# Two of five weight batches widened to sixteen units in a mixture-of-experts encoder

## The chip, the cores and the metric

The kernel runs on one core of a Trainium2 chip. The metric is device time in microseconds (us) from start to end of the program. A core has TensorE (PE, matmuls), VectorE (DVE), ScalarE (ACT), GpSimd (POOL), and SyncE (SP), which here issues transfers from the chip's memory. They run side by side and meet at semaphores.

## The reference, cut to what matters

Two groups of tokens (prompt: 256, sample: 1024) go through one encoder layer with shared weights. The part that takes most of the time is the last, sixteen experts, each of which takes 1/8 of the tokens of a group (32 of the prompt, 128 of the sample):

```python
def expert_choice_moe(x, w_router, w_gate, w_up, w_down):
    aff = jax.nn.softmax((xt @ w_router).astype(jnp.float32), axis=-1)
    gates, idx = lax.top_k(aff.T, cap)
    xs = xt[idx]
    def expert(args):
        xe, wg, wu, wd = args
        return (jax.nn.silu(xe @ wg) * (xe @ wu)) @ wd
    ys = lax.map(expert, (xs, w_gate, w_up, w_down))
    ys = ys * gates[..., None].astype(ys.dtype)
    out = jnp.zeros_like(xt).at[idx.reshape(-1)].add(ys.reshape(-1, D))
```

All is float32; a token has 1024 columns, and the inner width of an expert is 2816.

## The kernel before

**Units.** The weights of an expert are cut into 66 units of 128 x 1024 numbers (512 KB): 44 of gate and up, which alternate, and 22 of down. The inner width is cut into six slices (`CHUNKS`, numbered 0 to 5): units 0 to 7 make slice 0, 8 to 15 slice 1, 16 to 23 slice 2, 24 to 31 slice 3, 32 to 39 slice 4, 40 to 43 the half-wide slice 5.

**The road of a unit.** SP loads it into one of `RING` = 20 places (`raw_units`, line 578). ACT copies it to a shortened form, its high half (`unit_high`, line 1256), DVE subtracts that from the unit for the low half (line 1316), and both lie in one of `SPLIT` = 6 places (`w_parts`). TensorE multiplies the 128 sample rows in three products, high by high, low by high and high by low: 6 matmuls of 512 columns a gate or up unit (lines 913 to 915), 6 a down unit (line 956). ACT may shorten unit n only when TensorE has finished unit n - 6.

**The short rows.** The 32 prompt rows are multiplied by the unshortened units, straight from the ring, with four 128 x 32 column tiles of TensorE side by side (gate and up at line 932, down at line 969). They aren't done unit by unit but in batches: after the unit that ends a batch, TensorE does the short products of all units of that batch in one row. `BATCH_ENDS` (line 60) lists the ends. Only at the end of a batch are its places in the ring given back (semaphore `raw_used`), so that SP, which issues its loads in order, waits ahead of the first load that goes into a place of the next batch:

```python
for n in range(RING, EXPERTS * UNITS):
    e, u = divmod(n - RING, UNITS)
    if u in FIRST_OF_BATCH:
        sp.wait_ge(s_raw, e * NB + FIRST_OF_BATCH[u] + 1)
    sp.dma_start(unit_dst(n), unit_src(n // UNITS, n % UNITS))
```

**A slice's end.** When a slice is complete, ACT takes the silu of its gate for sample rows (`silu`, line 1203, with unit end + 6) and DVE multiplies by up (`hidden`, unit end + 7). For the short rows, `silu_short` (line 1210) stands on ACT right behind the shortening of unit (batch end + 6), and `hidden_short` (line 1653) on DVE right behind the low half of that same unit. Later TensorE turns the inner rows of the slice, sample and short rows at once, by transposes (`hidden_transposes`, line 938); it does so after the unit that `TURN_AT` names, slice by slice, and waits there for both `hidden` and `hidden_short` of the slice. Six units later ACT copies the turned rows (`hidden_high`, line 1217), with the seventh DVE makes their low half (`hidden_low`, line 1660). The PSUM banks of the slice are free only then: there are three pairs of banks, so slice 3 starts (unit 24) after `hidden_low` of slice 0, slice 4 (unit 32) after that of slice 1, slice 5 (unit 40) after that of slice 2. `gate_up` waits for it (line 905).

Thus the order of each engine is written out by hand, as a walk over units 0 to 65 with extra steps hung on unit numbers. An engine that waits in a step holds up all its later steps.

Of the kernel before, what the change touches and what calls it, by code (L numbers as in the profile page):

```python
# [56 lines left out]

BATCH_ENDS = [11, 23, 35, 43, 55, 65]  # L60
NB = len(BATCH_ENDS)
FIRST_OF_BATCH = {end - (end - ([-1] + BATCH_ENDS)[i]) + 1: i for i, end in enumerate(BATCH_ENDS)}
CHUNK_END = [8 * c + 7 for c in range(NC - 1)] + [GU_UNITS - 1]

SHORT_BATCH = [min(i for i, b in enumerate(BATCH_ENDS) if b >= end) for end in CHUNK_END]

TURN_AT = [19, 27, 31, 39, 47, 51]
XS_TURN_AT = 55

LAST_SHORT_AT = 60  # L70
# [24 lines left out]
def build(nc, a, outs):  # L95
# [10 lines left out]
    with ExitStack() as ctx:  # L106
# [475 lines left out]
        def _(pe):  # L582
# [335 lines left out]
            def short_gate_up(e, end):  # L918

                first = BATCH_ENDS[BATCH_ENDS.index(end) - 1] + 1 if end != BATCH_ENDS[0] else 0  # L920
                if first == 0:
# [16 lines left out]
            def hidden_transposes(e, c):  # L938
                C, n = e * NC + c, CHUNKS[c][1]
                gate_bank, up_bank = pair(e, c)  # L940
                pe.wait_ge(s_mul, C + 1)
                pe.wait_ge(s_mul_p, C + 1)
                for i in range(n // P):
                    nc.tensor.transpose(psum[:, gate_bank, i * P:(i + 1) * P], hid[:, c % 2, i * P:(i + 1) * P], ident)  # L944
                nc.tensor.transpose(psum[0:n // 4, up_bank, 0:P], hid_p[:, c % 2, 0:n // 4], ident).then_inc(s_hT, 1)

            def down(e, f):
                slot = (e * UNITS + GU_UNITS + f) % SPLIT
                if f % 4 == 0:
                    pe.wait_ge(s_hid, e * NC + f // 4 + 1)  # L950
                if f == 0:
                    pe.wait_ge(s_hid, e * NC + NC - 2)
                    pe.wait_ge(s_hp, e * NC + NC - 2)
                for h_part, w_part in ((HI, HI), (HI, LO), (LO, HI)):
                    for half in range(2):
                        last = nc.tensor.matmul(psum[:, pair(e, NC)[half], :], h_parts[:, h_part, f, :],  # L956
                                                w_parts[:, w_part, slot, half * 512:half * 512 + 512],
                                                start=f == 0 and (h_part, w_part) == (HI, HI), stop=f == FT - 1 and h_part == LO)
                last.then_inc(s_unit, 1)

            def short_down(e, end):

                first = BATCH_ENDS[BATCH_ENDS.index(end) - 1] + 1 - GU_UNITS
                if first == 0:
                    pe.wait_ge(s_mul_p, e * NC + NC - 1)
                pe.wait_ge(s_hp, e * NC + (end - GU_UNITS) // 4 + 1)
                for f in range(first, end - GU_UNITS + 1):
                    for g in range(4):
                        last = nc.tensor.matmul(psum[32 * g:32 * g + 32, short_bank(e, NC), 0:QUARTER], h_short[:, f, :],  # L969
                                                raw[:, (e * UNITS + GU_UNITS + f) % RING, g * QUARTER:(g + 1) * QUARTER],  # L970
                                                start=f == 0, stop=f == FT - 1)
                last.then_inc(s_raw, 1)

            for e in range(EXPERTS):
                pe.wait_ge(s_xsL, 2 * e + 1)
                for u in range(UNITS):
# [5 lines left out]
                    else:  # L982
                        down(e, u - GU_UNITS)
                    if u in TURN_AT:
                        hidden_transposes(e, TURN_AT.index(u))
                    if u == XS_TURN_AT and e < EXPERTS - 1:
# [4 lines left out]
                    if e == EXPERTS - 1 and u == LAST_SHORT_AT:  # L991
                        for n in range(EXPERTS * UNITS - (UNITS - 1 - u), EXPERTS * UNITS):
                            pe.wait_ge(s_unit_in[n % RING], 16 * (n // RING + 1))
                        short_down(e, UNITS - 1)
                    elif u in BATCH_ENDS and (e, u) != (EXPERTS - 1, UNITS - 1):
                        (short_gate_up if u < GU_UNITS else short_down)(e, u)
# [3 lines left out]
        def _(act):  # L1000
# [209 lines left out]
            def silu_short(e, c):  # L1210
                n4 = CHUNKS[c][1] // 4
                act.wait_ge(s_raw, e * NB + SHORT_BATCH[c] + 1)
                if e * NC + c >= 2:
                    act.wait_ge(s_mul_p, e * NC + c - 1)
                nc.scalar.activation(sg_p[:, c % 2, 0:n4], psum[:, short_bank(e, c), 0:n4], ACT.Silu).then_inc(s_silu_p, 1)  # L1215

            def hidden_high(e, c):
                f0, nf = CHUNKS[c][0] // P, CHUNKS[c][1] // P
                gate_bank, up_bank = pair(e, c)
                act.wait_ge(s_hT, e * NC + c + 1)  # L1220
                nc.scalar.copy(h_parts[:, HI, f0:f0 + nf, :], psum[:, gate_bank, 0:nf * P].rearrange("p (f s) -> p f s", s=P)).then_inc(s_hh, 1)
                if nf == 4:
                    nc.scalar.copy(h_short[:, f0:f0 + 4, :],
                                   psum[:, up_bank, 0:P].rearrange("p (f s) -> p f s", s=CAP_P)).then_inc(s_hp, 1)
                else:

                    quarters = psum[0:64, up_bank, 0:P].rearrange("p (f i s) -> p f i s", i=2, s=CAP_P)
                    nc.scalar.copy(h_short[0:64, f0:f0 + 2, :], quarters[:, :, 0, :])
                    nc.scalar.copy(h_short[64:P, f0:f0 + 2, :], quarters[:, :, 1, :]).then_inc(s_hp, 1)
# [36 lines left out]
            for e in range(EXPERTS):  # L1266
                for u in range(UNITS):
# [4 lines left out]
                    for c in range(NC):  # L1272
                        if u == BATCH_ENDS[SHORT_BATCH[c]] + 6:
                            silu_short(e, c)
                    if u - 6 in TURN_AT:
                        hidden_high(e, TURN_AT.index(u - 6))
                    if u == 5 and e:
# [13 lines left out]
        def _(dve):  # L1291
# [361 lines left out]
            def hidden_short(e, c):  # L1653
                n4 = CHUNKS[c][1] // 4
                dve.wait_ge(s_silu_p, e * NC + c + 1)
                if e * NC + c >= 2:
                    dve.wait_ge(s_hT, e * NC + c - 1)
                nc.vector.tensor_tensor(hid_p[:, c % 2, 0:n4], sg_p[:, c % 2, 0:n4], psum[:, short_bank(e, c), n4:2 * n4], ALU.mult).then_inc(s_mul_p, 1)  # L1658

            def hidden_low(e, c):  # L1660
                f0, nf = CHUNKS[c][0] // P, CHUNKS[c][1] // P
                dve.wait_ge(s_hh, e * NC + c + 1)
                low(h_parts[:, LO, f0:f0 + nf, :], psum[:, pair(e, c)[0], 0:nf * P].rearrange("p (f s) -> p f s", s=P),
                    h_parts[:, HI, f0:f0 + nf, :]).then_inc(s_hid, 1)
# [19 lines left out]
            for e in range(EXPERTS):  # L1684
                for u in range(UNITS):
# [7 lines left out]
                    for c in range(NC):  # L1693
                        if u == BATCH_ENDS[SHORT_BATCH[c]] + 6:
                            hidden_short(e, c)
                    if u - 7 in TURN_AT:
                        hidden_low(e, TURN_AT.index(u - 7))
                    if u == XS_TURN_AT + 8 and e < EXPERTS - 1:
# [172 lines left out]
```

## Time and profile before

| | us |
|---|---|
| median of three runs | 2724.23 (2723.8 to 2725.75) |
| the profiled execution, its own time | 2723.64 |
| its span in the trace | 2721.8 |
| TensorE busy in the span | 2634.6 (97%) |
| VectorE busy | 1797.0 (66%) |
| ScalarE busy | 1549.6 (57%) |

The experts take from about 690 us to the end. A view called the timeline lists instructions in order of time, like ones merged with their count; the start is counted from the start of the span. What stands in brackets at the end of a row is the idle time of the engine before it and what ended it. The view of transfers gives the time from a transfer's issue to its landing. The view of stretches gives for each stretch the busy time and the number of instructions of each engine, the granted clock of TensorE (1.00 is 2.4 GHz, 0.50 is 1.2 GHz) and what the transfers took.

### The profile page before, as it was taken

What the parts mean: (1) busy time and instruction counts of PE and PEld (TensorE: products, weight loads), DVE (VectorE), ACT (ScalarE), POOL (GpSimd) and SP (SyncE); (2) the same over time, 40 slices, a digit from 0 to 9 for tenths busy, and PEclk for the clock granted to TensorE, in tenths of its full rate; (3) what the DMA queues carried; (4) which work ended last, traced back from release to release, by engine and by line L of the source; (5) the groups of instructions that cost most, each with busy time, mean ns of one, the idle gap of its engine ahead of it and who ended that gap; (6) DMA issues with size and microseconds to landing.
All of it is one profiled execution on the core that took longest, in us unless ns stands there. A gap on an engine that the chain in (4) does not pass through costs nothing.

```text
span 2721.8 us, 49717 instructions
## 1 busy us (share of the span) xinstructions
PE 2634.6 (97%) x20698; PEld 2064.4 (76%) x20698; DVE 1797.0 (66%) x2183; ACT 1549.6 (57%) x2001; POOL 227.5 (8%) x217
## 2 busy tenths in 40 slices
PE   8999999995899999999999999999999999999997
PEld 8898777784677777777777777777777777777765
DVE  4331366657777677667766776776676767767788
ACT  3102477621666666666656666666666666666663
POOL 0100132000000000000000010000000000000044
PEclk9999999997899999999999999999999999999998
DMA  5000234233678788878768797888788687878895
GB/s 187 32 32 21 76 91 115 92 124 147 237 283 306 274 285 299 305 270 318 275 253 305 283 315 268 284 300 297 276 320 281 257 293 282 313 272 285 298 338 213
DMA packets 299003, 646.50 MB, mean 238 GB/s; under 512 B 22899, under 2 KB 72499, under 8 KB 298739
## 3 DMA queue, kind: packets, MB, share of 16 engines
q1 hardware_dynamic: 288124, 610.95, 62.2%
q0 software_dynamic: 9024, 26.87, 3.6%
q10 hardware_dynamic: 1632, 5.51, 0.5%
q8 instruction: 164, 2.69, 0.4%
q14 instruction: 59, 0.48, 0.0%
HBM read 607.34 MB, written 26.28 MB: 233 GB/s over the span
## 4 chain that ended last, share of the span: by engine, by line
PE 93%; DVE 4%; issue 1%; ACT 1%; DMA 0%; POOL 0%; ACTq 0%; SPq 0%; DVEq 0%; POOLq 0%
PE banks L956 17%; PE banks L602 14%; PE banks L913 12%; PE banks L914 12%; PE banks L915 12%; PE banks L932 11%; PE banks L969 5%; PE banks L763 2%; PE banks L729 2%; DVE w_parts L1316 2%; PE banks L944 1%; PE banks L701 1%; PE banks L707 1%; PE banks L883 0%; ACT probs L1085 0%
## 5 line engine op out<-in xcount | busy, mean ns | idle before, releaser
L1316 DVE TENSOR_TENSOR w_parts<-raw_units,w_parts 128x1024 fp32r<-128x1024 f32 x1056 | 1272.7, 1227 | 445.2 <-ACT w_parts L1260 409.3
L1260 ACT CAST w_parts<-raw_units 128x1024 fp32r<-128x1024 f32 x1056 | 1106.2, 1056 | 538.1 <-PE banks L915 255.2
L913 PE MATMUL banks<-w_parts,xs_parts 128*128 128x512 f32 x1408 | 562.2, 399 | 4.4 <-DVE w_parts L1316 4.1
L914 PE MATMUL banks<-w_parts,xs_parts 128*128 128x512 f32 x1408 | 550.0, 391 | 0.0
L915 PE MATMUL banks<-w_parts,xs_parts 128*128 128x512 f32 x1408 | 549.8, 390 | 0.0
L956 PE MATMUL banks<-w_parts,h_parts 128*128 128x512 f32 x2112 | 498.3, 393 | 0.8 <-DVE w_parts L1316 0.8
L956 PEld LDWEIGHTS banks<-w_parts,h_parts 128*128 128x128 f32 x2112 | 391.4, 188 | 90.9 <-issue 10.0
L913 PEld LDWEIGHTS banks<-w_parts,xs_parts 128*128 128x128 f32 x1408 | 264.8, 188 | 82.7 <-issue 25.9
L932 PE MATMUL banks<-raw_units,xs_short 128*32 128x256 f32 (+1 forms) x6144 | 317.5, 362 | 0.0
L915 PEld LDWEIGHTS banks<-w_parts,xs_parts 128*128 128x128 f32 x1408 | 264.7, 188 | 56.8
L914 PEld LDWEIGHTS banks<-w_parts,xs_parts 128*128 128x128 f32 x1408 | 265.0, 188 | 51.2
L932 PEld LDWEIGHTS banks<-raw_units,xs_short 128*32 128x32 f32 x6144 | 188.4, 110 | 124.2 <-issue 22.5
L1805 POOL DMA_INDIRECT acc_rows<-ys,idx x15 | 31.2, 2077 | 1687.8 <-ACT ys_prompt L1242 1687.8
L602 PE MATMUL banks<-x_parts,win_parts 128*128 128x512 f32 (+1 forms) x864 | 165.7, 354 | 0.0
L602 PEld LDWEIGHTS banks<-x_parts,win_parts 128*128 128x128 f32 x864 | 142.8, 189 | 22.7
L969 PE MATMUL banks<-raw_units,h_short 128*32 128x256 f32 x2816 | 158.6, 380 | 0.0
L969 PEld LDWEIGHTS banks<-raw_units,h_short 128*32 128x32 f32 x2816 | 88.2, 110 | 63.5 <-issue 8.5
L1215 ACT ACTIVATE silu_gate_short<-banks 128x128 f32<-128x128 f32 x96 | 22.3, 267 | 191.7 <-PE banks L932 191.7
L1391 DVE CUSTOM_DVE_ANT_0 scored<-banks,relT 128x1024 f32<-128x1024 f32 (+1 forms) x80 | 81.9, 1061 | 57.2 <-PE banks L707 36.1
L602 PE MATMUL banks<-win_parts,x_parts 128*128 128x256 f32 x960 | 117.5, 284 | 0.0
L602 PEld LDWEIGHTS banks<-win_parts,x_parts 128*128 128x128 f32 x960 | 115.7, 192 | 0.2 <-issue 0.2
L1658 DVE TENSOR_TENSOR hidden_short<-silu_gate_short,banks 128x128 f32<-128x128 f32 x96 | 23.6, 274 | 118.5 <-ACT silu_gate_short L1215 118.5
(216 smaller groups left out, 2080.2 us busy)
## 6 DMA issues: line engine op xcount, KB each, us to landing
raw_units<-in_w_gate SPq DMA_DIRECT2D x352, 512.0 KB, 8.9
raw_units<-in_w_up SPq DMA_DIRECT2D x352, 512.0 KB, 9.6
raw_units<-in_w_down SPq DMA_DIRECT2D x352, 512.0 KB, 8.0
win_raw<-in_w_in SPq DMA_DIRECT2D x10, 1024.0 KB, 5.3
relT<-rel_bias SPq DMA_DIRECT2D x8, 960.0 KB, 4.6
x_rows<-x SPq DMA_DIRECT2D x10, 512.0 KB, 2.6
acc_rows<-ax SPq DMA_DIRECT2D x10, 512.0 KB, 2.8
fin<-acc_rows POOLq DMA_DIRECT2D x10, 512.0 KB, 7.3
```

The costliest lines, as they stand in the source:

```text
L602: last = nc.tensor.matmul(out, w_of(wp), x_of(xp), start=first and n == 0, stop=last_one and n == 2)
L729: last = nc.tensor.transpose(psum[:, b + k // 4, k % 4 * P:(k % 4 + 1) * P], probs[n % 4][:, k * P:(k + 1) * P], ident)
L763: last = nc.tensor.matmul(psum[HD * i:HD * i + HD, bank, 0:P], v_rows[:, S_TILE + k, h * HD:(h + 1) * HD], probsT[tiles[i] % 4][:, k, :], ...
L913: nc.tensor.matmul(out, xs_parts[:, HI, k, :], w_hi, start=k == 0, stop=False)
L914: nc.tensor.matmul(out, xs_parts[:, LO, k, :], w_hi, start=False, stop=False)
L915: last = nc.tensor.matmul(out, xs_parts[:, HI, k, :], w_lo, start=False, stop=k == KT - 1)
L932: last = nc.tensor.matmul(psum[32 * g:32 * g + 32, short_bank(e, c), 0:n // 2].rearrange("p (j f) -> p j f", j=2), xs_short[:, k, e % 4 * ...
L956: last = nc.tensor.matmul(psum[:, pair(e, NC)[half], :], h_parts[:, h_part, f, :], w_parts[:, w_part, slot, half * 512:half * 512 + 512], ...
L969: last = nc.tensor.matmul(psum[32 * g:32 * g + 32, short_bank(e, NC), 0:QUARTER], h_short[:, f, :], raw[:, (e * UNITS + GU_UNITS + f) % RI ...
L1260: nc.scalar.copy(w_parts[:, HI, n % SPLIT, :], raw[:, n % RING, :]).then_inc(s_hi, 1)
L1316: return nc.vector.tensor_tensor(out, whole, high.bitcast(F32), ALU.subtract)
L1391: return nc.vector.tensor_tensor_reduce(out=scored[:, n % 2, cols], in0=src, in1=relT[h % 2][:, lo:hi + 1][:, ::-1], scale=1.0, scalar=3e3 ...
```

## The change

```diff
-BATCH_ENDS = [11, 23, 35, 43, 55, 65]
+BATCH_ENDS = [15, 31, 43, 54, 65]
-TURN_AT = [19, 27, 31, 39, 47, 51]
+TURN_AT = [19, 27, 35, 39, 47, 51]
```

The batches of an expert had 12, 12, 12, 8, 12 and 10 units; they have 16, 16, 12, 11 and 11. Slice 2 is turned after unit 35 in place of unit 31. Everything hung on `BATCH_ENDS` moves with it: SP's waits, `silu_short` and `hidden_short`.

On VectorE, in the first expert (L1316 is the low half of a unit or, where it writes `h_parts`, `hidden_low`; L1651 is `hidden`, L1658 `hidden_short`), the rows from the start of unit 5 to the second `hidden_low` were:

```order
L1316 TENSOR_TENSOR w_parts<-raw_units,w_parts 128x1024 x10
L1651 TENSOR_TENSOR hidden<-silu_gate,banks 128x512
L1316 TENSOR_TENSOR w_parts<-raw_units,w_parts 128x1024 x3
L1658 TENSOR_TENSOR hidden_short<-silu_gate_short,banks 128x128
L1316 TENSOR_TENSOR w_parts<-raw_units,w_parts 128x1024 x5
L1651 TENSOR_TENSOR hidden<-silu_gate,banks 128x512
L1316 TENSOR_TENSOR w_parts<-raw_units,w_parts 128x1024 x4
L1316 TENSOR_TENSOR h_parts<-banks,h_parts 128x512
L1316 TENSOR_TENSOR w_parts<-raw_units,w_parts 128x1024 x3
L1658 TENSOR_TENSOR hidden_short<-silu_gate_short,banks 128x128 x2
```

and are:

```order
L1316 TENSOR_TENSOR w_parts<-raw_units,w_parts 128x1024 x10
L1651 TENSOR_TENSOR hidden<-silu_gate,banks 128x512
L1316 TENSOR_TENSOR w_parts<-raw_units,w_parts 128x1024 x7
L1658 TENSOR_TENSOR hidden_short<-silu_gate_short,banks 128x128 x2
L1316 TENSOR_TENSOR w_parts<-raw_units,w_parts 128x1024
L1651 TENSOR_TENSOR hidden<-silu_gate,banks 128x512
L1316 TENSOR_TENSOR w_parts<-raw_units,w_parts 128x1024 x4
L1316 TENSOR_TENSOR h_parts<-banks,h_parts 128x512
```

The first `hidden_short` stood behind the low half of unit 17 and stands behind that of unit 21, beside the one of slice 1; the turn that reads it is after unit 19 in both kernels.

On SyncE, the loads of units 42 to 65 of the first expert (the last two gate and up loads and the down units) were:

```order
L578 DMA raw_units<-in_w_gate 128x4x256
L578 DMA raw_units<-in_w_up 128x4x256
L578 DMA raw_units<-in_w_down 128x1024 [waits raw_used]
L578 DMA raw_units<-in_w_down 128x1024 x11
L578 DMA raw_units<-in_w_down 128x1024 [waits raw_used]
L578 DMA raw_units<-in_w_down 128x1024 x7
L578 DMA raw_units<-in_w_down 128x1024 [waits raw_used]
```

and are:

```order
L578 DMA raw_units<-in_w_gate 128x4x256
L578 DMA raw_units<-in_w_up 128x4x256
L578 DMA raw_units<-in_w_down 128x1024 x8
L578 DMA raw_units<-in_w_down 128x1024 [waits raw_used]
L578 DMA raw_units<-in_w_down 128x1024 x11
L578 DMA raw_units<-in_w_down 128x1024 [waits raw_used]
```

The waits stood ahead of units 20, 32, 44, 56 and 64 and stand ahead of units 20, 36, 52 and 64. The load of unit 20 is let go by the batch that ends at unit 11 before, at unit 15 after; that of unit 36 by the batch that ends at unit 31 after.

## Rows read from the trace of the kernel before

**Rows 1.** The page: the span, and busy time, share and instructions of TensorE.

```profile
span 2721.8 us, 49717 instructions
PE 2634.6 (97%) x20698; PEld 2064.4 (76%) x20698; DVE 1797.0 (66%) x2183; ACT 1549.6 (57%) x2001; POOL 227.5 (8%) x217
```

**Rows 2.** The view of stretches: almost all of the sixteen experts, columns by the heading.

```profile
core 0: us, PE busy (x) PEld busy (x) DVE busy (x) ACT busy (x) POOL busy (x), PEclk, DMA share, GB/s
697.00:2620.00 1923.00, 1922.63 (x15268) 1463.39 (x15267) 1356.57 (x1334) 1227.50 (x1487) 108.09 (x64) 1.00 0.81 290
```

**Rows 3.** Timeline of TensorE, fourteenth expert, round the batch after unit 23.

```profile
2360.08 0.39 PE L915 MATMUL banks<-w_parts,xs_parts 128*128 128x512 f32 x1
2360.40 5.39 PE L932 MATMUL banks<-raw_units,xs_short 128*32 128x256 f32 x96
2365.72 0.50 PE L913 MATMUL banks<-w_parts,xs_parts 128*128 128x512 f32 x1
...
2371.29 0.60 PE L944 MATMUL banks<-ident,hidden 128*128 128x128 f32 x4
...
2371.76 0.47 PE L913 MATMUL banks<-w_parts,xs_parts 128*128 128x512 f32 x1
```

**Rows 4.** Timeline of TensorE, last expert: a batch of ten units.

```profile
2691.20 4.52 PE L969 MATMUL banks<-raw_units,h_short 128*32 128x256 f32 x80
```

**Rows 5.** Timeline of SyncE: three loads behind the batch of rows 3.

```profile
2365.85 0.37 SPq L578 DMA_DIRECT2D raw_units<-in_w_gate  x1
2366.26 0.47 SPq L578 DMA_DIRECT2D raw_units<-in_w_up  x1
...
2367.80 0.67 SPq L578 DMA_DIRECT2D raw_units<-in_w_gate  x1
```

**Rows 6.** Transfers: first two of these loads, last column us from issue to landing.

```profile
raw_units<-in_w_gate SPq DMA_DIRECT2D x1, 512.0 KB, 3.9
raw_units<-in_w_up SPq DMA_DIRECT2D x1, 512.0 KB, 4.8
```

**Rows 7.** Transfers: the fifth of these loads.

```profile
raw_units<-in_w_gate SPq DMA_DIRECT2D x1, 512.0 KB, 8.5
```

**Rows 8.** Transfers: the second load behind the last expert's first batch.

```profile
raw_units<-in_w_up SPq DMA_DIRECT2D x1, 512.0 KB, 7.7
```

**Rows 9.** Timeline of ScalarE, same place as rows 3.

```profile
2373.49 1.05 ACT L1260 CAST w_parts<-raw_units 128x1024 fp32r<-128x1024 f32 x1 [0.24 <-PE banks L915]
2374.96 1.05 ACT L1260 CAST w_parts<-raw_units 128x1024 fp32r<-128x1024 f32 x1 [0.42 <-DMA raw_units<-in_w_up]
...
2377.66 1.06 ACT L1260 CAST w_parts<-raw_units 128x1024 fp32r<-128x1024 f32 x1 [0.29 <-DMA raw_units<-in_w_up]
2378.62 0.59 ACT L1208 ACTIVATE silu_gate<-banks 128x512 f32<-128x512 f32 x1
```

**Rows 10.** Timeline of VectorE, same place.

```profile
2366.16 0.48 DVE L1658 TENSOR_TENSOR hidden_short<-silu_gate_short,banks 128x128 f32<-128x128 f32 x2 [3.29 <-ACT silu_gate_short L1215]
2368.55 1.23 DVE L1316 TENSOR_TENSOR w_parts<-raw_units,w_parts 128x1024 fp32r<-128x1024 f32 x1 [1.90 <-ACT w_parts L1260]
2369.69 0.68 DVE L1651 TENSOR_TENSOR hidden<-silu_gate,banks 128x512 f32<-128x512 f32 x1
2370.29 3.58 DVE L1316 TENSOR_TENSOR w_parts<-raw_units,w_parts 128x1024 fp32r<-128x1024 f32 x3
2374.57 1.23 DVE L1316 TENSOR_TENSOR w_parts<-raw_units,w_parts 128x1024 fp32r<-128x1024 f32 x1 [0.71 <-ACT w_parts L1260]
```

**Rows 11.** Timelines of TensorE and VectorE, last expert: unit 32 starts late.

```profile
2631.99 0.47 PE L913 MATMUL banks<-w_parts,xs_parts 128*128 128x512 f32 x1 [4.07 <-DVE w_parts L1316]
2631.21 0.68 DVE L1316 TENSOR_TENSOR h_parts<-banks,h_parts 128x512 fp32r<-128x512 f32 x1
```

**Rows 12.** Stretches: the four us behind that wait, columns as in rows 2.

```profile
2632.00:2636.00 4.00, 4.00 (x11) 3.13 (x12) 3.96 (x6) 1.91 (x4) 2.47 (x2) 0.57 1.05 390
```

**Rows 13.** Timeline of TensorE: a wait in the attention stage.

```profile
319.35 0.73 PE L701 MATMUL banks<-k_high,q_parts 128*128 128x512 f32 x2 [2.09 <-DVE nmx L1391]
```

**Rows 14.** Stretches: four us round the end of that wait, columns as in rows 2.

```profile
319.00:323.00 4.00, 3.37 (x22) 2.43 (x23) 3.94 (x8) 2.93 (x5) 1.76 (x3) 1.00 1.06 285
```

## The prediction, as it was recorded before the run

> **What bounds the kernel now.** I read the page first: the span is 2721.8 us and TensorE is busy for 2634.6 of it [rows 1]. An average hides the stages, so next the view of stretches over the experts: of 1923.00 us TensorE is busy for 1922.63, at clock 1.00 [rows 2]. The experts are one unbroken row of matmuls. Two things follow. Taking anything off TensorE's own row there gives its whole length back, and any wait put into it costs its whole length, since nothing behind it has slack to take it up. All the engines that feed TensorE are hidden now; the question is whether they still are.
>
> Why they are: at the end of a batch the ring still holds loaded units that TensorE hasn't used, 20 less the batch's length: 8 behind a batch of 12. All steps within the next 8 units then run on loaded weights. Behind a batch of 16 it is 4.
>
> **Part one, what is taken away.** There is one batch fewer in each of 16 experts; the short matmuls themselves are the same. What goes is the fixed cost of a switch into a batch and back. Twelve units take 5.39 us [rows 3] and ten 4.52 [rows 4], thus 0.435 us a unit. From the last wide matmul ahead of a batch to the first behind it there are 2365.72 - 2360.08 = 5.64 us [rows 3], of which 12 x 0.435 = 5.22 are the units and 0.23 the wide matmul's own share (four units, 24 matmuls, take 2371.29 - 2365.72 = 5.57). That leaves 0.19 us, and the first wide matmul behind is slower than the rest (0.50 against 0.39, as is the one behind a turn, 0.47 [rows 3]), so up to 0.35 in all. I take 0.3: 16 x 0.3 = **-5 us** (bounds -3 to -6).
>
> **Part two, the turn now waits for a load.** This is the main term. The first batch ends with unit 15, and slice 0 is turned after unit 19. The turn needs `hidden_short` of slice 0, and that stands on DVE behind the low half of unit 21. Unit 21 goes into a place that only the batch of units 0 to 15 gives back. So the turn waits for a transfer issued after the batch: the second one. Before, the same step lay behind unit 17, long since loaded. I count from the end of the batch, 2360.40 + 5.39 = 2365.79 in rows 3:
> - TensorE comes to a turn that stands four units behind a batch at 2371.29 - 2365.79 = **5.50** [rows 3]. That row is slice 1's turn, which in the kernel before is as near to its batch as this, but with the units loaded.
> - The second load is issued at 2366.26, or 0.47 [rows 5], and lands 4.8 later [rows 6]: 5.27. ACT starts its cast as soon as it has landed, DVE's low half starts 2374.57 - 2373.49 = 1.08 behind the cast [rows 9, 10], the next DVE step 2369.69 - 2368.55 = 1.14 behind that [rows 10]. That makes 7.49. The silu and the short silu on ACT come within that time (the silu starts 2378.62 - 2377.66 = 0.96 behind the cast and takes 0.59 [rows 9]). `hidden_short` takes 0.48 for two [rows 10], 0.27 for the first, and TensorE starts 0.10 behind a DVE step that it waits for (2631.99 against 2631.21 + 0.68 [rows 11]). Together **7.88**.
>
> The turn waits 7.88 - 5.50 = 2.4 us. The second batch of 16 ends with unit 31, and slice 2 is turned after unit 35, with its `hidden_short` behind unit 37, again the second load: the same 2.4 us. The move of that turn from 31 to 35 costs nothing by itself; at 31 it would have stood ahead of the batch that it needs.
>
> The Trainium skill's page "DMA: Bandwidth & Descriptors", section "Anatomy of one DMA", fits a transfer as about 2.0 us plus its bytes at 436 GB/s; it is a rule that speaks against this change, since it puts a fixed time on each first load. For 512 KB that is an estimate of 3.2 us against the 3.9 of rows 6, and by it each turn would wait some 0.7 us less and the time be some 22 us lower; the page fits GpSimd's path, these loads are SP's, and I go by the rows.
>
> **Part three, slices 3 and 5 wait for their banks.** What a stall releases must be followed on. The turn ends late, and DVE is behind. Unit 24 (slice 3) may start only after `hidden_low` of slice 0, which stands on DVE behind the low half of unit 26. Before, a batch of short matmuls lay between the turn and unit 24; now nothing does. TensorE starts unit 20 at 7.88 + 0.47 (the turn, 2371.76 - 2371.29 [rows 3]) = 8.35 and comes to unit 24 at 8.35 + 5.57 = **13.92**. DVE, from 7.49: two short steps 0.48, the low half of unit 22 1.14, `hidden` of slice 1 0.60 (2370.29 - 2369.69), four low halves at 3.58 / 3 = 1.19 [rows 10], `hidden_low` 0.68 and 0.10 to TensorE [rows 11]: **15.25**, a wait of 1.3. The other bound is the load of unit 26, the seventh: the fifth is issued 2.01 behind the batch [rows 5] and lands 8.5 later [rows 7], two more follow 1.35 apart (casts let go by transfers, 2377.66 - 2374.96 = 2.70 for two [rows 9]): 13.2, then 1.08 + 1.14 + 0.68 + 0.10 = 16.2, a wait of 2.3. I take 1.6, nearer to DVE's chain, since the fifth load of these rows had itself come late by the pace of 1.35. In the second half unit 40 (slice 5) needs `hidden_low` of slice 2 behind unit 42, as many steps on; but slice 3's turn lies between, which brings TensorE 0.47 later: 0.8 to 1.8, I take 1.1. This sort of wait is no fancy: the trace has one, the 4.07 us ahead of unit 32 in the last expert, where DVE has the final norm to do as well. The row names the low halves, but the step that ends just before is `hidden_low` on the same line [rows 11].
>
> The batches of 12, 11 and 11 units leave 8 and 9 units loaded, and their turns or waits fall within these: nothing.
>
> **Sum.** An expert: 2.4 + 1.6 + 2.4 + 1.1 = 7.5 us; 16 x 7.5 = 120. In the last expert the second load behind the first batch takes 7.7 in place of 4.8 [rows 8] because of the final norm's own transfers: +3 (0 to +8, and a part of the 4.07 may merge with it). The profiled execution took 2723.64, 1.8 more than its span, and lies 0.6 under the median, which I neglect. 2723.6 - 5 + 120 + 3 = **2842 us**. Bounds: with waits of 2.4, 1.15, 2.4 and 0.7 (DVE's low halves at 1.14) 106 - 6 = +100, or 2824; with 2.8, 2.3, 2.8 and 1.8 (a load half a us late) 155 - 3 + 8 = +160, or 2884.
>
> **Rivals.**
> - *The turn waits alone.* If DVE and the loads catch up by units 24 and 40, part three is nothing: 2723.6 - 5 + 16 x 4.8 = 2795 us. Against it: DVE's chain of steps alone is 1.3 us late. 12%.
> - *The clock falls.* Behind the 4.07 us wait the granted clock of the next 4 us is 0.57 [rows 12], partly at 1.2 GHz: 0.43 x 4 = 1.7 us lost. If each of the 32 turn waits did that, 55 us more: 2897. Against it: a wait of 2.09 us in the attention stage was followed by 1.00 [rows 13, 14], and TensorE would be idle for about 2.2 here, nearer to that. 12%. [...]
> - *The loads come in time, not slower.* If the second load landed within 5.50 - 2.61 = 2.89 us of the batch's end, no turn would wait, and the saved switches alone were left: 2719 us. From that point on the change gains. Against it: 5.27, and even the first load takes 3.9 [rows 6]. 3%.
>
> **How the numbers follow.** The forecast has 73%, the rivals 12, 12 and 3. The predicted time is the forecast's, 2842. The range goes from the first rival to just over the upper bound, 2793 to 2885, and leaves out the clock and the gain. A measurement of this kernel can tell about 0.2% (5.4 us) from no change; the last rival lies at that edge, so 1% faster, 3% the same, 96% slower.
>
> **What would show it.** In the trace after: waits of TensorE at line 944 for `hidden_short`, two an expert, about 2.4 us each; waits at lines 913 to 915, two an expert, of 1 to 2 us, ended by DVE line 1316; batches of 16 units of about 7.15 us at line 932 and one batch fewer; the clock still at 1.00 through the experts. Were there no wait at line 944, part two would be wrong and with it all; waits at line 913 alone would mean that the loads hold up TensorE in another way.

## The result, and the profile after

The changed kernel takes 2856.53 us (median of 4 runs, 2852.7 to 2858.18), the one before in the same runs 2724.62: a ratio of 1.0482, with a 95% interval of 1.0464 to 1.0500. The forecast was 2842 us with a range of 2793 to 2885: slower by 118 us, where it is 132.

The page of the profile after, parts 1 and 2 (against rows 1; the last line is TensorE's granted clock in 40 slices of the span):

```profile
span 2856.4 us, 49717 instructions
PE 2670.4 (93%) x20698; PEld 2086.1 (73%) x20698; DVE 1790.6 (63%) x2183; ACT 1533.9 (54%) x2001; POOL 227.7 (8%) x217
...
PEclk9999999996999999999999999999999999999998
```

The same instructions, a span 134.6 us longer, and TensorE's share down from 97% to 93%. Its waits, from the view of waits (engine, line, what it waited for: us in total, times, the longest):

```profile
PE banks L944 <- DVE hidden_short L1658: 74.7, 32, 3.7
...
PE banks L913 <- DVE h_parts L1316: 16.4, 10, 2.9
PE banks L913 <- DVE w_parts L1316: 11.1, 10, 3.0
```

Thirty-two waits at the turn, two an expert, stand where there was one of 0.3 us. The waits at line 913 are, all but three short ones, those for banks: both rows name the one line on which DVE makes low halves, `hidden_low` among them. In the kernel before TensorE stood idle for less than 0.4 us in all from 697 to 2620 us [rows 2].

One of these places in full, third expert. TensorE's timeline (the batch, the turn, unit 24, the next batch):

```profile
984.23 7.11 PE L932 MATMUL banks<-raw_units,xs_short 128*32 128x256 f32 x128
...
999.18 0.63 PE L944 MATMUL banks<-ident,hidden 128*128 128x128 f32 x4 [2.18 <-DVE hidden_short L1658]
...
1006.57 0.47 PE L913 MATMUL banks<-w_parts,xs_parts 128*128 128x512 f32 x1 [1.19 <-DVE w_parts L1316]
...
1018.26 7.11 PE L932 MATMUL banks<-raw_units,xs_short 128*32 128x256 f32 x128
```

and what it hung on, SyncE's second load, ScalarE's casts of units 20 and 21, VectorE's steps:

```profile
991.82 0.47 SPq L578 DMA_DIRECT2D raw_units<-in_w_up  x1
```

```profile
995.17 1.05 ACT L1260 CAST w_parts<-raw_units 128x1024 fp32r<-128x1024 f32 x1 [8.74 <-DMA raw_units<-in_w_gate]
996.53 1.05 ACT L1260 CAST w_parts<-raw_units 128x1024 fp32r<-128x1024 f32 x1 [0.32 <-DMA raw_units<-in_w_up]
```

```profile
996.25 2.59 DVE L1316 TENSOR_TENSOR w_parts<-raw_units,w_parts 128x1024 fp32r<-128x1024 f32 x2 [8.57 <-ACT w_parts L1260]
998.76 0.48 DVE L1658 TENSOR_TENSOR hidden_short<-silu_gate_short,banks 128x128 f32<-128x128 f32 x2
...
1001.12 4.75 DVE L1316 TENSOR_TENSOR w_parts<-raw_units,w_parts 128x1024 fp32r<-128x1024 f32 x4
1005.78 0.68 DVE L1316 TENSOR_TENSOR h_parts<-banks,h_parts 128x512 fp32r<-128x512 f32 x1
```

ScalarE stood idle for 8.74 us: it had shortened all that was loaded, and the ring held no further unit to shorten. The batch ends at 984.23 + 7.11 = 991.34. From there the turn starts at 7.84 us, worked out beforehand as 7.88; unit 24 at 15.23, worked out as 15.25 by DVE's chain.

**The slow clock.** What the forecast held unlikely came to pass in part. The second expert has the same wait at the turn, 2.21 us, and then this, on TensorE's timeline and in the view of stretches (columns as in rows 2; the four us behind the turn of the second and of the third expert):

```profile
851.80 7.11 PE L932 MATMUL banks<-raw_units,xs_short 128*32 128x256 f32 x128
...
866.79 0.63 PE L944 MATMUL banks<-ident,hidden 128*128 128x128 f32 x4 [2.21 <-DVE hidden_short L1658]
...
886.00 7.11 PE L932 MATMUL banks<-raw_units,xs_short 128*32 128x256 f32 x128
```

```profile
866.80:870.80 4.00, 4.00 (x14) 3.25 (x15) 3.86 (x5) 3.38 (x5) 0.00 (x0) 0.59 1.05 386
999.20:1003.20 4.00, 4.00 (x21) 3.40 (x22) 3.86 (x5) 3.39 (x5) 0.00 (x0) 1.00 1.05 387
697.00:2800.00 2103.00, 1999.32 (x15596) 1515.71 (x15594) 1394.42 (x1387) 1241.00 (x1523) 127.24 (x82) 0.98 0.76 272
```

The granted clock is 0.59 behind the one and 1.00 behind the other, and 14 matmuls pass where 21 could. It fell to its lower level, 1.2 GHz, behind 17 of the 32 turns, and behind three of the waits for banks; one of these slow stretches is twice as long as the others and counts as two below. But behind the 17 turns there is mostly no wait at unit 24 or 40: TensorE comes there 1.7 us later by itself. From the end of the batch to the start of the next it is 886.00 - 858.91 = 27.09 us with the slow clock and 1018.26 - 991.34 = 26.92 without. The slow clock and the wait for banks take each other's place.

The account of the 134.6 us: an idle time shown is 0.16 less than the delay, since a matmul's end is drawn 0.39 behind its start while the next would follow after 0.23.

| term | forecast | measured |
|---|---|---|
| 32 waits at the turn | 77 | 74.7 + 32 x 0.16 = 80 |
| waits for banks | 43 | 27.5 + 20 x 0.16 = 31, less 4 that were there before |
| slow clock | none | 21 times 1.7 = 36, less 2 that were there before |
| last expert, beyond the above | 3 | in the rows above |
| 16 switches less | -5 | -5, not seen apart |
| together | 118 | 136 |

### The profile page after: what moved, and what is told of

Its sections match the earlier page's. It is cut to its first block, busy times and chain, and to the rows that moved or that the text cites. A ratio compares the mean times of both kernels' runs of the same rounds, so it can differ in the third digit from the quotient of the medians.

```text
span 2856.4 us, 49717 instructions
## 1 busy us (share of the span) xinstructions
PE 2670.4 (93%) x20698; PEld 2086.1 (73%) x20698; DVE 1790.6 (63%) x2183; ACT 1533.9 (54%) x2001; POOL 227.7 (8%) x217
## 4 chain that ended last, share of the span: by engine, by line
PE 80%; DMA 7%; DVE 6%; issue 3%; ACT 2%; SPq 1%; POOL 0%; ACTq 0%; DVEq 0%; POOLq 0%
PE banks L956 16%; PE banks L602 14%; PE banks L932 11%; PE banks L913 9%; PE banks L914 8%; PE banks L915 8%; DMA raw_units<-in_w_up 7%; PE banks L969 5%; DVE w_parts L1316 3%; PE banks L763 2%; PE banks L729 2%; SPq L578 1%; ACT w_parts L1260 1%; PE banks L944 1%; PE banks L701 1%
## 5 line engine op out<-in xcount | busy, mean ns | idle before, releaser
L1316 DVE TENSOR_TENSOR w_parts<-raw_units,w_parts 128x1024 fp32r<-128x1024 f32 x1056 | 1269.2, 1225 | 686.2 <-ACT w_parts L1260 657.5
L913 PE MATMUL banks<-w_parts,xs_parts 128*128 128x512 f32 x1408 | 573.8, 408 | 29.0 <-DVE h_parts L1316 16.4
L914 PE MATMUL banks<-w_parts,xs_parts 128*128 128x512 f32 x1408 | 560.4, 398 | 0.0
L915 PE MATMUL banks<-w_parts,xs_parts 128*128 128x512 f32 x1408 | 559.2, 397 | 0.0
L913 PEld LDWEIGHTS banks<-w_parts,xs_parts 128*128 128x128 f32 x1408 | 271.8, 193 | 110.0 <-DVE w_parts L1316 36.5
L915 PEld LDWEIGHTS banks<-w_parts,xs_parts 128*128 128x128 f32 x1408 | 271.5, 193 | 59.6
L914 PEld LDWEIGHTS banks<-w_parts,xs_parts 128*128 128x128 f32 x1408 | 272.1, 193 | 53.7
L944 PE MATMUL banks<-ident,hidden 128*128 128x128 f32 x352 | 58.3, 287 | 74.7 <-DVE hidden_short L1658 74.7
L944 PEld LDWEIGHTS banks<-ident,hidden 128*128 128x128 f32 x352 | 43.7, 146 | 95.6 <-issue 87.2
```

The lines of the kernel that those rows point to most:

```text
L913: nc.tensor.matmul(out, xs_parts[:, HI, k, :], w_hi, start=k == 0, stop=False)
L914: nc.tensor.matmul(out, xs_parts[:, LO, k, :], w_hi, start=False, stop=False)
L915: last = nc.tensor.matmul(out, xs_parts[:, HI, k, :], w_lo, start=False, stop=k == KT - 1)
L1316: return nc.vector.tensor_tensor(out, whole, high.bitcast(F32), ALU.subtract)
```

## The experiments

All times are medians, and ratios go against runs of the kernel before on the same chip. A leg, below, is the time on TensorE's timeline from the end of a batch to the start of the next.

**The turn alone, and a batch of fourteen.** Two controls: the new turn with the old batches, and a first batch of 14 units with its turn as near behind it as in the changed kernel.

```diff
-TURN_AT = [19, 27, 31, 39, 47, 51]
+TURN_AT = [19, 27, 35, 39, 47, 51]
```

> The kernel before with the later turn of slice 2 alone (35 in place of 31), batches as before. Theory (the turn's move is free, all of the loss is the two wide batches): 2724.6 us, within 3. Rival (the later turn brings hidden_low of slice 2 too late for unit 40): waits at unit 40 of up to 1.1 us in 16 experts, up to 2742 us.

2725.5 us, ratio 1.0007 (0.9997 to 1.0016). The move of the turn is free.

```diff
-BATCH_ENDS = [11, 23, 35, 43, 55, 65]
+BATCH_ENDS = [13, 23, 35, 43, 55, 65]
-TURN_AT = [19, 27, 31, 39, 47, 51]
+TURN_AT = [17, 27, 31, 39, 47, 51]
```

> The kernel before with a first batch of 14 units (ends 13, 23, 35, 43, 55, 65) and slice 0 turned after unit 17, again four units behind its batch. The step of hidden_short stands behind unit 19, which is the last of the six units still loaded. Theory (a turn so near behind its batch waits only when its step needs a load issued behind that batch): no wait at line 944, 2724 us within 4. Rival (a turn four units behind a wide batch is too near in any case, since ACT and DVE have the short rows to do first): 16 waits of 1 to 2 us and some slow clock, 2745 to 2780 us.

2727.69 us, ratio 1.0009 (1.0000 to 1.0018), and one wait at a turn in all, in the last expert:

```profile
PE banks L944 <- DVE hidden_short L1658: 2.2, 1, 2.2
```

Neither the nearness of the turn nor a longer batch is the trouble, as long as the unit that the step hangs on is loaded.

**One wide batch.** The second batch has 8 units, so that short matmuls lie between the turn and unit 24.

```diff
-BATCH_ENDS = [11, 23, 35, 43, 55, 65]
+BATCH_ENDS = [15, 23, 35, 43, 54, 65]
```

> Only the first batch is wide: batches of 16, 8, 12, 8, 11 and 11 units, turns as before. Theory (a turn four units behind a wide batch waits for the second load, and the bank wait of unit 24 is there only because no short matmuls lie between): 16 waits at line 944 of 2.2 to 2.4 us (38 us), no wait at line 913 in the first fifteen experts, since 3.7 us of short matmuls now stand ahead of unit 24; the clock falls behind about half of the waits as in the changed kernel (17 of 32), 8 x 1.7 = 14 us: about 2777 us (2762 to 2795). Rival (DVE and the loads are late for unit 24 whatever stands ahead of it): waits of about 1.1 us at line 913 as well, some 16 us more.

2781.58 us, ratio 1.0211 (1.0194 to 1.0228). TensorE's waits behind the attention stages:

```profile
PE banks L944 <- DVE hidden_short L1658: 38.2, 16, 3.4
PE banks L913 <- DVE w_parts L1316: 3.8, 1, 3.8
```

Sixteen waits at the turn, and of those for banks only the one of the last expert. Here the slow clock has no wait to hide and is paid in full: from the batch to the next 742.38 - 726.85 = 15.53 us where it fell, 998.27 - 984.26 = 14.01 where it didn't. Over the first fifteen experts, with the wait at the turn taken off, it is 13.4 us in the ten where it fell and 11.8 in the five where it didn't: 1.6 us a fall.

```profile
719.74 7.11 PE L932 MATMUL banks<-raw_units,xs_short 128*32 128x256 f32 x128
734.63 1.09 PE L944 MATMUL banks<-ident,hidden 128*128 128x128 f32 x4 [2.12 <-DVE hidden_short L1658]
742.38 3.66 PE L932 MATMUL banks<-raw_units,xs_short 128*32 128x256 f32 x64
...
977.15 7.11 PE L932 MATMUL banks<-raw_units,xs_short 128*32 128x256 f32 x128
992.12 0.63 PE L944 MATMUL banks<-ident,hidden 128*128 128x128 f32 x4 [2.20 <-DVE hidden_short L1658]
998.27 3.66 PE L932 MATMUL banks<-raw_units,xs_short 128*32 128x256 f32 x64
```

**The short step earlier.** In the changed kernel, on ACT and on DVE:

```diff
-                        if u == BATCH_ENDS[SHORT_BATCH[c]] + 6:
+                        if u == BATCH_ENDS[SHORT_BATCH[c]] + (4 if c < 4 else 6):
```

> The changed kernel, but the short silu and hidden_short of slices 0 to 3 stand behind the step of unit (batch end + 4), which is loaded, in place of + 6, which is not. Theory (the loads hold up the whole chain; the turn is only where it shows first): the waits at line 944 vanish, and the waits ahead of units 24 and 40 grow by what they lost, to about 4 and 3.3 us; waits that long bring the clock down nearly each time: 2835 to 2890 us. Rival (the place of hidden_short is the cause, and mending it mends most): 2724.6 - 5 + 16 x 2.7 = about 2763 us.

2896.55 us, ratio 1.0637 (1.0619 to 1.0655), slower than the change:

```profile
PE banks L913 <- DVE h_parts L1316: 95.5, 32, 6.2
PE banks L913 <- DVE w_parts L1316: 10.5, 18, 1.8
```

No wait at line 944 is left, and the waits for banks, 27.5 us in the changed kernel, are 95.5, 32 waits of some 3 us (4 and 3.3 were expected); the second row is waits for single units. The time lies 6 us above the range expected. The shortest legs behind the two wide batches are as in the changed kernel, 26.81 and 21.23 us against 26.91 and 21.39. So the time to be lost is set by when `hidden_low` is done; an earlier turn only makes TensorE wait for it in one piece, and that brings the slow clock (23 times in the experts) with nothing behind it to take up. Taking away the row with the most waiting in it was no cure.

**TensorE kept busy.** In the changed kernel, ahead of the wait at the turn (the added transposes write what the turn overwrites):

```diff
                 pe.wait_ge(s_mul, C + 1)
+                if c in (0, 2):
+                    for _ in range(18):
+                        nc.tensor.transpose(psum[:, gate_bank, 0:P], ident, ident)
                 pe.wait_ge(s_mul_p, C + 1)
```

> The changed kernel, with 18 transposes of the identity ahead of the turns of slices 0 and 2, where TensorE waits: they write a part of a bank that the turn overwrites, take about 2 us of the wait of 2.3, and keep TensorE from idling. Theory (a late clock hides the wait for the banks, which stands behind it): no stretch at 1.2 GHz between 700 us and the last expert, and in its place a wait of 1.1 to 1.2 us ahead of units 24 and 40 behind all 32 turns in place of 15: 2724.6 - 5 + 32 x 2.5 + 32 x 1.35 = about 2843 us. Rival (the clock's loss is simply on top): 2856.5 - 34 = about 2822 us. Rival (the clock doesn't depend on the idle turn): 2856 us, with as many slow stretches.

2864.22 us, ratio 1.0509 (1.0491 to 1.0526). The waits (the lines have moved by three: L947 is the turn, L1319 the low halves) and the clock of the experts:

```profile
PE banks L913 <- DVE h_parts L1319: 29.6, 18, 2.7
PE banks L913 <- DVE w_parts L1319: 27.2, 17, 4.7
PE banks L947 <- DVE hidden_short L1661: 10.4, 24, 1.4
```

```profile
697.00:2620.00 1923.00, 1866.83 (x14742) 1430.41 (x14743) 1256.93 (x1239) 1132.21 (x1388) 89.26 (x46) 1.00 0.75 270
```

The clock stays up but for four places, and one more in the last expert: it does depend on the idle turn. The waits for banks double, from 27.5 to 57 us, and the time isn't lower; it is 8 us higher, though the intervals of the two ratios overlap. So the clock's 36 us weren't to be had on top: that rival is out. The total I had expected (2843) was too low; the transposes take 2.13 us and in 8 turns end after `hidden_short`, and the waits for banks have long ones in them, behind late loads (see the sum, below).

**The low half earlier too.** The short step as above, and for all slices:

```diff
-                    if u - 6 in TURN_AT:
-                        hidden_high(e, TURN_AT.index(u - 6))
+                    if u - 3 in TURN_AT:
+                        hidden_high(e, TURN_AT.index(u - 3))
...
-                    if u - 7 in TURN_AT:
-                        hidden_low(e, TURN_AT.index(u - 7))
+                    if u - 4 in TURN_AT:
+                        hidden_low(e, TURN_AT.index(u - 4))
```

> The changed kernel with hidden_short of slices 0 to 3 at (batch end + 4) and, for all slices, hidden_high at (turn + 3) and hidden_low at (turn + 4) in place of + 6 and + 7. Theory (the whole loss is the date of hidden_low behind a wide batch, which hangs on the load of the seventh unit; put behind the fourth it comes before TensorE needs the banks): waits at lines 944 and at units 24 and 40 nearly gone, small waits of 0.3 to 0.5 us for unit after unit, since loads come at TensorE's own pace; 1 us a wide batch and as much again for loads that come late: 2750 to 2790 us. Rival (four units of loaded weights are too few whatever the order): over 2820 us.

2785.77 us, ratio 1.0223 (1.0207 to 1.0239). Nothing waits for `hidden_low` or at a turn any more; what is left are many small waits for units themselves:

```profile
PE banks L913 <- DVE w_parts L1316: 31.1, 43, 1.9
```

Of the 132 us this gives back 71. The rest I put down to the four loaded units: gate and up loads come at 1.35 us each, TensorE uses such a unit in 1.36 (six matmuls of 0.227), and whatever comes late behind the batch can't be made up before the next. The larger ring, below, tests this.

**A ring of 24.** Eight loaded units behind a batch of 16, bought with 4 places for split weights, for the five batches and for the old six:

```diff
-RING = 20
-SPLIT = 6
+RING = 24
+SPLIT = 4
...
-FIRST_UNITS = 5
+FIRST_UNITS = 4
...
-        w_parts = place("w_parts", 20480, 2, SPLIT, UW, dt=F32R)
+        w_parts = place("w_parts", 24576, 2, SPLIT, UW, dt=F32R)
```

> The changed kernel with a ring of 24 units, paid for with 4 places of split weights in place of 6 (and the first 4 units in place of 5 split ahead of the gathered rows). Behind a batch of 16 there are 8 loaded units, as behind 12 in a ring of 20. Theory (what matters is how many loaded units are left): no wait at line 944 or for banks; within 5 us below to 5 above the same ring with the six old batches. Rival (a burst of 16 loads let go at once is the trouble, or 7 us of short matmuls in a row): slower than that by 50 us or more.

> The kernel before (six batches, old turns) with the ring of 24 and 4 places of split weights, to be held against the run with five batches. Theory: ACT and DVE can run only 4 units ahead of TensorE, which costs little where all units are loaded, more in the last expert: 2724 to 2750 us. Rival (6 places are needed to bridge the short batches): a wait behind every batch, 2780 us or more.

2812.95 us (ratio 1.0317, 1.0303 to 1.0331) and 2782.38 (1.0211, 1.0197 to 1.0225). Neither expectation held. Six batches cost 57 us, as much as their rival had said, if not with a wait behind every batch, and five are 31 us above six, where I had put them within 5 and the rival 50 or more. ACT, only four units ahead, reaches the steps at turn + 6 and + 7 too late for the banks. The waits with five batches, and the main one with six:

```profile
PE banks L913 <- DVE w_parts L1316: 32.5, 18, 2.0
PE banks L913 <- DVE h_parts L1316: 30.9, 17, 5.1
```

```profile
PE banks L913 <- DVE w_parts L1316: 28.3, 19, 4.1
```

The waits at the turn are gone but for one of 1.2 us in the last expert, as the theory has it, but those for banks are there with either set of batches, twice an expert with five and once with six. The pair settles nothing on the rest, so both were run once more with the steps where 4 places reach them (+ 3 and + 4, and for five batches the short step of slices 0 to 3 at + 4).

> The five batches with a ring of 24 and 4 places of split weights, and with hidden_short at (batch end + 4) for slices 0 to 3 and hidden_high and hidden_low at (turn + 3) and (turn + 4): all that a slice's start needs now lies within the 8 loaded units and within the 4 units that ACT and DVE can run ahead. Theory (the loss of the change is loaded units that are too few, the loss of the larger ring is the + 6 and + 7 that its 4 places can't reach in time): no wait at lines 913, 944 or 956 from 700 us to the last expert, 2715 to 2735 us. Rival (16 loads at once, or short matmuls of 7 us in a row, cost by themselves): 2750 us or more.

> The same with the six old batches and turns (ring of 24, 4 places, hidden_high at + 3, hidden_low at + 4, hidden_short as before). Theory: no waits either, and 3 to 6 us above the run with five batches, which is what 16 batches' switches cost: 2720 to 2740 us. Rival (switches into and out of a batch cost nothing that can be seen): the same time as with five.

2742.93 us for five (ratio 1.0061, 1.0048 to 1.0075), 2754.44 for six (1.0102, 1.0086 to 1.0117). With five:

```profile
PE banks L913 <- DVE w_parts L1316: 11.3, 22, 1.7
PE banks L956 <- DVE w_parts L1316: 4.3, 5, 1.4
```

Two batches of 16 and no wait at a turn. Both times lie above what the theories had, 2735 and 2740 at most, and five stay under the rival's 2750. Two thirds of the waits shown stand in the last expert; in the fifteen others an expert usually takes 125.4 us, from the end of the last batch of the one before to the end of its own, and 124.7 in the kernel before. So a burst of sixteen loads, 7.1 us of short matmuls and the 4 places together cost some 0.7 us an expert there, and the first two are out as a cause. With the same early steps a ring of 24 takes 43 us less than the ring of 20 above (2785.77): that is the loaded units, less whatever 4 places cost. Five batches are 11.5 us ahead of six in this form, more than the 3 to 6 expected; but the two differ in the places of their turns too, and each has its own small waits, so this isn't the price of a switch. That both are over the kernel before because of the 4 places is likely, but no run has 4 places in a ring of 20.

**The old kernel with the low half earlier**, the diff of "The low half earlier too" on the kernel before.

> The kernel before with hidden_high and hidden_low at + 3 and + 4 alone. Theory: in fifteen experts nothing waits, so nothing is gained; in the last the wait of 4.07 us for hidden_low of slice 1 and the 1.7 us of slow clock behind it shrink: 2717 to 2724 us. Rival (ACT, which waits for the turn three units earlier, falls behind with the weights): waits ahead of down units, 2730 us or more.

2735.69 us, ratio 1.0037 (1.0023 to 1.0050): slower, so the expectation was wrong and the rival right, though most of the waits are ahead of gate and up units, not down units. The wait of 4.07 us and its slow clock are gone, but there are smaller ones in their place in the last expert, and in each other expert one of 0.4 us at line 913. There ACT stands idle for 3.5 us ahead of `hidden_high` of slice 3, turned after unit 39, and shortens the next unit only behind it:

```profile
1148.59 0.59 ACT L1221 CAST h_parts<-banks 128x512 fp32r<-128x512 f32 x1 [3.52 <-PE banks L945]
```

No kernel run here beats the one before.

## Why the prediction was right, and where it was off

**What bounds the kernel**: right. TensorE was one unbroken row, and the waits put into it came out of the end in full.

**The turn waits for the second load**: right in mechanism, place and size: 32 waits, 2.4 us forecast, 2.33 idle and so 2.5 lost on average. The landing from rows 6 carried it, 4.8 us then and 996.53 - 991.82 = 4.7 here. (The terms written for the start of the turn add up to 7.86, not 7.88; nothing hangs on it.) The fit of the Trainium skill's page "DMA: Bandwidth & Descriptors", section "Anatomy of one DMA", by which I had estimated some 22 us less in all, is one for GpSimd's path, and SP's loads don't follow it: the first load behind the third expert's first batch took 3.7 us from issue to landing, where the estimate by the fit is 3.2.

**The banks wait behind it**: right that following the stall on brings a second one, and the wide batch followed by short matmuls shows why it wasn't there before. Where the clock stayed up, these waits were 1.1 to 1.2 us in the plain places, or 1.3 lost, against 1.6 and 1.1 taken. The first was taken too high for the bound by the seventh load: it was put at 13.2 us behind the batch and lands at 12.05 in the median, so DVE's chain, 1.3 late, is the one that counts.

**The clock**: the step that failed. I gave it 12% because a wait of 2.09 us in the attention stage was followed by 1.00 [rows 13, 14]. One place in one execution was too little. In the profile of the kernel with added transposes that same wait, again 2.09 us, is followed by a slow stretch:

```profile
319.04 0.73 PE L701 MATMUL banks<-k_high,q_parts 128*128 128x512 f32 x2 [2.09 <-DVE nmx L1394]
...
320.50:324.50 4.00, 4.00 (x20) 3.69 (x20) 3.93 (x11) 3.05 (x5) 2.81 (x4) 0.57 0.84 229
```

So an idle time of this length brings the clock down at some times and not at others: this one in five of the thirteen traces. And its price was mis-thought as well: the rival put 1.7 us on top for each turn, where it mostly takes the place of the wait for banks. By this, 2897 would have been too high even if all 32 had fallen. That the forecast came out near all the same is in part luck: it left the clock out, and the clock hid waits that the forecast had counted.

**The sum** was 17 us short of the account. By the plain places it would not have been: 32 x 2.5 and 32 x 1.3 make 122, against 120. What it left out is, for two thirds, that loads come late now and then. Over fifteen experts the leg behind the first wide batch is 27.51 us on average and 26.91 at the least, behind the second 21.92 and 21.39: 0.6 and 0.5 us, or 17 us over fifteen experts. The seventh load behind the batch, on which `hidden_low` hangs, lands 12.36 and 12.80 us behind the batch's end on average and 11.94 and 12.45 at the earliest, which makes 11 us over fifteen experts. Where the clock stays up, a leg is longer than the least by as much as its seventh load is later than the earliest, within 0.1 us: the latest one, by 2.41 us, has a leg 2.45 longer. The other 6 us are the clock: 0.1 to 0.3 us in plain places, and 1.6 behind each of two long waits for banks, where nothing hid it. In the run with added transposes the loads came later, 21 us by the same count or 10 more, and that run is 8 us slower. In the kernel before the loads were as uneven (the seventh from 11.85 to 13.76 us, where the trace shows it), but with 8 units in hand nothing saw it: there the legs behind the first two batches agree within 0.02 us. I had taken one value for each load; a term that hangs on a load with nothing in hand should have been taken at its mean, which is above the usual value.

**The switches**: 16 x 0.3 us can't be seen apart. An expert's batches take 7.11 + 7.11 + 5.41 + 4.96 + 4.96 = 29.55 us in place of 4 x 5.39 + 3.68 + 4.52 = 29.76, which bears out the smaller part of it, 0.2 us.

**The last expert**: 3 us were added for its late second load, and it did come out 10.4 us longer than before, where a plain expert is 7.3 longer. The number is right by luck, for the load isn't that late: it lands 5.1 us behind its issue, not 7.7. The wait at the turn is the longest, 3.7 us, with steps of the final norm (`fin`, `fin_stats`) on ACT and DVE between unit 20 and `hidden_short`:

```profile
2729.11 1.23 ACT L1246 ACTIVATE fin<-fin,minus_mean_rstd,rstd 128x1024 f32<-128x1024 f32 x1
2730.38 1.28 DVE L1672 BATCH_NORM_STATS2 fin_stats<-fin 128x6 f32<-128x512 f32 x2
2732.91 0.48 DVE L1658 TENSOR_TENSOR hidden_short<-silu_gate_short,banks 128x128 f32<-128x128 f32 x2
```

## What to carry to other kernels

When work is put into larger batches that share a ring, count what is left loaded at the end of a batch, and list every step hung on a unit behind that. Here a first batch of 14 units, with the step on the last loaded one, cost 2 us in all, and one of 16, with the step on the second unit still to be loaded, a wait of 2.3 us an expert. Follow the delay to the next thing that the late step frees, since the loss is set by the last step of the chain, and mending the wait with the largest total can move it or make it worse. A rare late transfer costs nothing while there is something in hand and its whole length when there isn't, so with nothing in hand the mean counts.

## What the runs showed of the hardware that I had not expected

TensorE's clock went to 1.2 GHz behind 17 of 32 idle times of 2.0 to 3.7 us, with others of the same length left at 2.4 GHz, and the one of 2.09 us in the attention stage did either, in different executions of kernels that are the same up to there. Each such fall cost about 1.6 us where no wait behind it hid it, and 0.1 to 0.3 us where the next wait would have been 1.2 us long anyway.
